# Two alternating sets of gated-DeltaNet preparation tiles, and norm and gate sums in another PSUM bank

### Which function is being tuned?

```python
def _l2norm(x):
    xf = x.astype(F32)
    return xf * lax.rsqrt(jnp.sum(xf * xf, axis=-1, keepdims=True) + EPS)

def _causal_conv_silu(xc, w):
    T = xc.shape[1] - (CONV_W - 1)
    y = xc[:, 0:T] * w[0]
    for i in range(1, CONV_W):
        y = y + xc[:, i:i + T] * w[i]
    return jax.nn.silu(y)

def _ab_layer(x, norm_g, w_in, sink, conv_w, a_log, dt_bias, onorm, w_out, k_buf, v_buf, conv_buf, s0, lead):
    h = _rmsnorm(x, norm_g)
    proj = jnp.einsum('btd,de->bte', h, w_in)
    qa, ka, va, za, xb, zb, bb, ab = _split(proj, AB_SIZES)
    ...
        oa = _swa_prompt(qa, ka, va, sink)
    ...
    c = _causal_conv_silu(xc, conv_w.astype(xb.dtype))
    qb, kb, vb = _split(c, (B_KEY, B_KEY, B_VAL))
    qb = _l2norm(qb.reshape(Bn, T, B_HEADS, B_DK)) * (B_DK ** -0.5)
    kb = _l2norm(kb.reshape(Bn, T, B_HEADS, B_DK))
    vb = vb.reshape(Bn, T, B_HEADS, B_DV)
    beta = jax.nn.sigmoid(bb.astype(F32))
    g = -jnp.exp(a_log.astype(F32)) * jax.nn.softplus(ab.astype(F32) + dt_bias.astype(F32))
    ob, s_new = _gated_delta_chunked(qb, kb, vb, beta, g, s0, lead)
    ob = _rmsnorm(ob.astype(x.dtype), onorm) * jax.nn.silu(zb.reshape(Bn, T, B_HEADS, B_DV))
    oa = oa.reshape(Bn, T, A_WIDTH) * jax.nn.silu(za)
    mix = jnp.concatenate([oa, ob.reshape(Bn, T, B_VAL)], axis=-1)
    y = x + jnp.einsum('bte,ed->btd', mix, w_out)
```

### Which lines change?

stage_pre writes one of two sets of tiles, by the parity of the tile: the set of before, or a second one made of tiles that only layer 1 used (la, sp1, bc_sb, qdT1, kinvT1) and some new small ones. The one SiLU over q, k and v (1536 columns) becomes three of 512, and the one square of 1024 columns becomes two of 512. The sums of squares, which went to pA[3] and pA[4], go to pA[1], first q, then k in the same columns; the two gate sums, which went to pA[2], go to pA[1] as well. stage_gdn reads the set of its tile. The staging tiles of the last convolution rows are others.

```diff
+        v4 = lambda t_: t_[:, :].rearrange("p (c t) -> p c t", c=4)
+        sm = lambda nm_: sb(nm_, [128, 4])
+        PRE = [dict(cq=cacc[:, 0:4, :], ck=cacc[:, 4:8, :], cv=cacc[:, 8:12, :], qTn=qTn[:, :, :], kTn=kTn[:, :, :],
+                    beta=beta, gc=gc, ngc=ngc, egl=egl, edk=edk, bdk=bdk, gh1=gh1[:, :, :]),
+               dict(cq=v4(la), ck=v4(sp1), cv=v4(bc_sb), qTn=qdT1[:, :, :], kTn=kinvT1[:, :, :],
+                    beta=sm("beta_b"), gc=sm("gc_b"), ngc=sm("ngc_b"), egl=sm("egl_b"), edk=sm("edk_b"), bdk=sm("bdk_b"),
+                    gh1=v4(fn_bc[:, 0:512]) if False else sb("gh1_b", [128, 4, 128]))]
...
         def stage_pre(it):
...
+                S_ = PRE[it % 2]
+                C3 = [S_["cq"], S_["ck"], S_["cv"]]
+                qTn, kTn, beta, gc, ngc, egl, edk, bdk, gh1 = (S_[k_] for k_ in ("qTn", "kTn", "beta", "gc", "ngc", "egl", "edk", "bdk", "gh1"))
                 dma(vld[:], valid[it * 128:(it + 1) * 128, :])
                 for c in range(12):
-                    act(cacc[:, c, :], xbT[:, c, 0:128], AF.Copy, scale=convw[:, 0, c:c + 1])
+                    cc = C3[c // 4][:, c % 4, :]
+                    act(cc, xbT[:, c, 0:128], AF.Copy, scale=convw[:, 0, c:c + 1])
                     for i in range(1, 4):
-                        stt(cacc[:, c, :], xbT[:, c, i:i + 128], convw[:, i, c:c + 1], cacc[:, c, :], ALU.mult, ALU.add)
+                        stt(cc, xbT[:, c, i:i + 128], convw[:, i, c:c + 1], cc, ALU.mult, ALU.add)
                 cp(xbT2[(it + 1) % 2][:, :, 0:3], xbT[:, :, 128:131], eng=POOL)
-                act(cacc[:], cacc[:], AF.Silu)
-                act(sq[:], cacc[:, 0:8, :], AF.Square)
-                for c in range(8):
-                    mm(pA[3 + c // 4][:, (c % 4) * 128:(c % 4 + 1) * 128], ones_b[:], sq[:, c, :])
+                for g_ in range(3):
+                    act(C3[g_], C3[g_], AF.Silu)
+                act(sq[:, 0:4, :], C3[0], AF.Square)
+                act(sq[:, 4:8, :], C3[1], AF.Square)
                 for hh in range(2):
-                    act(rn[:, hh * 4:(hh + 1) * 4, :], pA[3 + hh][:], AF.Ln, bias=epsc[:])
+                    for c in range(4):
+                        mm(pA[1][:, c * 128:(c + 1) * 128], ones_b[:], sq[:, hh * 4 + c, :])
+                    act(rn[:, hh * 4:(hh + 1) * 4, :], pA[1][:], AF.Ln, bias=epsc[:])
                     act(rn[:, hh * 4:(hh + 1) * 4, :], rn[:, hh * 4:(hh + 1) * 4, :], AF.Exp, scale=-0.5)
-                stt(qTn[:], cacc[:, 0:4, :], 128.0 ** -0.5, rn[:, 0:4, :], ALU.mult, ALU.mult)
-                tt(kTn[:], cacc[:, 4:8, :], rn[:, 4:8, :], ALU.mult)
+                stt(qTn, C3[0], 128.0 ** -0.5, rn[:, 0:4, :], ALU.mult, ALU.mult)
+                tt(kTn, C3[1], rn[:, 4:8, :], ALU.mult)
...
-                mm(pA[2][:, 0:4], triu_f[:], gval[:])
-                mm(pA[2][:, 4:8], ones_f[:], gval[:])
-                cp(gc[:], pA[2][:, 0:4])
-                ts(ngc[:], pA[2][:, 0:4], -1.0, ALU.mult)
-                act(egl[:], pA[2][:, 4:8], AF.Exp)
-                tt(edk[:], pA[2][:, 4:8], gc[:], ALU.subtract)
+                mm(pA[1][:, 0:4], triu_f[:], gval[:])
+                mm(pA[1][:, 4:8], ones_f[:], gval[:])
+                cp(gc[:], pA[1][:, 0:4])
+                ts(ngc[:], pA[1][:, 0:4], -1.0, ALU.mult)
+                act(egl[:], pA[1][:, 4:8], AF.Exp)
+                tt(edk[:], pA[1][:, 4:8], gc[:], ALU.subtract)
...
         def stage_gdn(it):
+            S_ = PRE[it % 2]
+            cv = S_["cv"]
+            qTn, kTn, beta, gc, ngc, egl, edk, bdk, gh1 = (S_[k_] for k_ in ("qTn", "kTn", "beta", "gc", "ngc", "egl", "edk", "bdk", "gh1"))
             Gb, Vb, Kb, Qb = pA[2], pA[3], pA[3], pA[4]
...
-                P.op(PE, lambda e, h=h: e.transpose(out=Vb[:, h * 128:(h + 1) * 128], in_=cacc[:, 8 + h, :], identity=ident_f[:]),
-                     reads=names(cacc[:, 8 + h, :], ident_f), writes=names(Vb))
+                P.op(PE, lambda e, h=h: e.transpose(out=Vb[:, h * 128:(h + 1) * 128], in_=cv[:, h, :], identity=ident_f[:]),
+                     reads=names(cv[:, h, :], ident_f), writes=names(Vb))
...
-            tt(qdT4[:], qTn[:], egcb4[:], ALU.mult)
+            tt(qdT4[:], qTn, egcb4[:], ALU.mult)
```

More of the change, by code:

```diff
@@ L705, in build_nc, with cstp2 @@
         memset(kTa[2][:], 0.0); memset(vtok[2][:], 0.0)
-        cstp = [la, sp1, bc_sb]
+        cstp = [ebT, einvT, edec]
+        v4 = lambda t_: t_[:, :].rearrange("p (c t) -> p c t", c=4)
[5 more added lines that the diff above has]
+                    gh1=v4(fn_bc[:, 0:512]) if False else sb("gh1_b", [128, 4, 128]))]
         bkA = [pA[0], pA[5]]
+        def cstp2(j_):
+            t_ = cstp[j_]
+            return t_[0:3, :, :].rearrange("p c t -> p (c t)") if j_ < 2 else t_[0:3, :]
         def stageA(it):
@@ L745, in stageA @@
                         if c % 4 == 3:
-                            cp(cstp[(c - 3) // 4][0:3, :], pA[0][0:3, :])
+                            cp(cstp2(c // 4), pA[0][0:3, :])
                     for j_ in range(3):
-                        dma(pconv[:, j_ * 512:(j_ + 1) * 512], cstp[j_][0:3, :], eng=POOL)
+                        dma(pconv[:, j_ * 512:(j_ + 1) * 512], cstp2(j_), eng=POOL)
         def stage_swa(it):
@@ L778, in stage_pre @@
         def stage_pre(it):
-                xc = xt[it % 2]
                 sza, szb, kvg, qTa, xbT = sza2[it % 2], szb2[it % 2], kvg2[it % 2], qTa2[it % 2], xbT2[it % 2]
-                vcur, vprev = vtok[it % 3], vtok[(it + 2) % 3]
-                kcur, kprev = kTa[it % 3], kTa[(it + 2) % 3]
+                S_ = PRE[it % 2]
+                C3 = [S_["cq"], S_["ck"], S_["cv"]]
+                qTn, kTn, beta, gc, ngc, egl, edk, bdk, gh1 = (S_[k_] for k_ in ("qTn", "kTn", "beta", "gc", "ngc", "egl", "edk", "bdk", "gh1"))
```

### Where does the old version spend its time?

How to read it: one execution, slowest core, us unless ns; L and a number is a source line. 1 busy time by engine, 2 the same in 40 slices (tenths; PEclk the granted TensorE clock), 3 DMA queues, 4 the chain that set the end, 5 groups by cost and what they waited for, 6 DMA issues and landing times.

```text
span 8960.0 us, 125022 instructions; the slowest of 8 cores (8875.8 to 8960.0 us)
## 1 busy us (share of the span) xinstructions
PE 5500.2 (61%) x36020; PEld 3221.9 (36%) x36020; DVE 4248.1 (47%) x11866; ACT 4188.1 (47%) x9488; POOL 485.0 (5%) x962
## 2 busy tenths in 40 slices
PE   2466666666666666666666643666666666665555
PEld 0244444444444444444444421333333333332332
DVE  3456666666666666666666643222222222222222
ACT  1355555555555555555555521433433343444443
POOL 4000000000000000000000021000000000000000
PEclk6566776677767677677666655666666666677777
DMA  5100000000000000000000023000000000000000
GB/s 143 33 15 15 15 15 15 15 15 15 15 15 15 15 15 15 15 15 15 15 15 15 15 71 99 24 19 19 19 22 22 19 19 20 23 19 21 22 19 22
DMA packets 177630, 218.61 MB, mean 24 GB/s; under 512 B 37552, under 2 KB 139760, under 8 KB 176914
## 3 DMA queue, kind: packets, MB, share of 16 engines
q1 hardware_dynamic: 153922, 126.36, 5.0%
q0 software_dynamic: 23040, 84.24, 2.5%
HBM read 128.61 MB, written 84.23 MB: 24 GB/s over the span
## 4 chain that ended last, share of the span: by engine, by line
PE 36%; DVE 20%; ACT 20%; issue 17%; DMA 4%; POOL 1%; DVEq 1%; ACTq 1%; SPq 0%; POOLq 0%
PE p_pA L338 32%; PE p_pTb L342 4%; ACT L352 4%; DVE s_cacc L368 3%; DVE s_otmp L368 2%; ACT s_cacc L352 2%; DVE s_mix L356 2%; ACT s_p_sb L352 2%; DVE s_s_sb L356 2%; ACT s_otmp L352 1%; DVE s_nmrow L364 1%; ACT s_xbT L373 1%; DVE s_mrow L385 1%; DVE s_x1t L368 1%; POOL s_Wall L364 1%
## 5 line engine op out<-in xcount | busy, mean ns | idle before, releaser
L338 PE MATMUL p_pA<-s_hT,s_Wall 128*128 128x128 bf16 (+1 forms) x11224 | 1414.7, 264 | 237.1 <-DVE s_xbT L375 134.5
L338 PEld LDWEIGHTS p_pA<-s_hT,s_Wall 128*128 128x128 bf16 (+1 forms) x11224 | 1001.4, 118 | 346.2 <-issue 324.5
L338 PE MATMUL p_pA<-s_Wall,s_hT 128*128 128x512 bf16 (+2 forms) x2984 | 968.5, 410 | 195.0 <-POOL s_Wall L364 157.3
L352 ACT ACT_TABLE_LOAD x661 | 848.1, 1283 | 484.0 <-PE p_pA L338 201.6
L338 PE MATMUL p_pA<-s_Wall,s_mixT 128*128 128x512 bf16 (+1 forms) x2112 | 754.1, 536 | 162.8 <-ACT s_mixT L373 162.8
L368 DVE SCALAR_TENSOR_TENSOR s_cacc<-s_xbT,s_convw,s_cacc 128x128 f32<-128x128 f32 x2340 | 719.2, 347 | 144.6 <-ACT s_cacc L352 72.6
L352 ACT ACTIVATE s_p_sb<-s_s_sb,s_nmrow 128x256 bf16<-128x256 f32 x520 | 264.9, 509 | 601.7 <-DVE s_nmrow L364 600.9
L342 PE MATMUL p_pTb<-s_ident_b,s_mix 128*128 128x128 bf16 (+1 forms) x1056 | 221.3, 261 | 512.3 <-DVE s_mix L356 510.1
L338 PEld LDWEIGHTS p_pA<-s_Wall,s_mixT 128*128 128x128 bf16 (+1 forms) x2112 | 262.3, 129 | 613.8 <-issue 569.1
L342 PE MATMUL p_pTb<-s_ident_b,s_p_sb 128*128 128x128 bf16 (+1 forms) x1056 | 268.5, 262 | 338.5 <-ACT s_p_sb L352 299.1
L338 PEld LDWEIGHTS p_pA<-s_Wall,s_hT 128*128 128x128 bf16 (+1 forms) x2984 | 299.7, 104 | 457.1 <-issue 374.8
(11 more groups left out here) (387 smaller groups left out, 12045.1 us busy)
## 6 DMA issues: line engine op xcount, KB each, us to landing
s_xt<-xp SPq DMA_DIRECT2D x65, 512.0 KB, 3.8
x1d<-s_x1t POOLq DMA_DIRECT2D x65, 512.0 KB, 4.6
s_xt<-x1d SPq DMA_DIRECT2D x65, 512.0 KB, 3.2
yp<-s_x1t POOLq DMA_DIRECT2D x65, 512.0 KB, 2.9
s_xt<-w1t SPq DMA_DIRECT2D x10, 512.0 KB, 4.0
s_x1t<-w1t SPq DMA_DIRECT2D x10, 512.0 KB, 3.9
s_xt<-w0f SPq DMA_DIRECT2D x9, 512.0 KB, 4.1
s_gh<-sdn SPq DMA_DIRECT2D x16, 256.0 KB, 3.2
```

The costliest lines, as they stand in the source:

```text
L338: P.op(PE, lambda e: e.matmul(out, lhsT=lhsT, rhs=rhs, start=start, stop=stop), reads=names(lhsT, rhs), writes=names(out))
L352: P.op(eng, lambda e: e.activation(out=out, in_=in_, func=func, **kw), reads=names(in_, bias, scale), writes=names(out, accum))
```

### How fast was the old version?

| | |
|---|---|
| time, median of 3 runs (lowest to highest) | 8918.97 us (8884.7 to 8921.13) |
| the profiled execution, time and span of its slowest core | 8961.07 us, 8960.0 us |
| busy in the span: PE, DVE, ACT | 61%, 47%, 47% |
| busy of 1000 us of layer 0 (3000 to 4000 us): PE, DVE, ACT | 664.63, 643.04, 552.84 us |
| granted TensorE clock in that stretch | 0.71 |
| layer 0's tiles / reload of weights / layer 1's tiles | about 250 to 5200 / 5200 to 5600 / 5600 to 8960 us |
| norm matmul on sq, mean of one | 220 ns |
| logarithm of the norm, 128x512, mean of one | 685 ns |
| gate matmul (4 columns), mean of one | 239 ns |

### What was expected?

Layer 0 was taken as bound by a chain of latencies, 76.4 us a tile, not a full engine. Dm 2.8 us earlier less 1.3 us for a table load: net 1.5 us times 65, about 98 us; 8825 us, likely 8650 to 9020.

### Did it help?

The kernel now needs 10.5% more time.

The changed kernel takes 9834.45 us (median of 9 runs, 9819.59 to 9941.91) against 8910.21 us for the kernel before (median of 10): a ratio of 1.1047, with a 95% interval of 1.1023 to 1.1071. It is 10.5% slower.

A forecast was written before the change was run, and what follows sets the result against it.

The forecast's parts named there:

- the worst case that was named: Layer 0: SiLU's q and k parts both land among exponentials, four more loads a tile, 5.1 us against 2.8: 9070 us; slower 0.28.
- attention starts 5.5 us later, and this should stay off the path: Layer 0: attention shares the gates' and norms' bank, starts some 5.5 us later, but last scores precede the delta rule's end by 13 us.
- The term of the gain: Layer 0, decay matrix: its G matmuls no longer wait for the cumulative gates in their bank, so Dm comes 2.8 us earlier.
- The SiLU term: Layer 0, ScalarE: SiLU in three parts adds one or two pairs of table loads a tile; one load, 1.3 us, on the path.
- The second tile set frees little: Layer 0 preparation: the second set of tiles frees little, since the banks already ordered preparation behind the previous tile; no size given.

### Why was the prediction wrong?

The forecast was 8825 us, 1% faster. The measured time is 9834 us, 10.5% slower, outside the range and beyond the worst case that was named (9070 us).

**The main cause.** The change makes attention late, and a shared PSUM bank makes the delta rule wait for it. Attention and the delta rule of a tile both transpose through the bank pTb[1]. The program keeps all accesses to a bank in recorded order, and the eight attention heads are recorded among the delta rule's five transposing steps. So a late head delays the delta rule, which is the path from tile to tile. With the transposes of attention moved out of that bank, and everything of the change kept, the kernel took 9013.91 us, 1.4% over the kernel before instead of 10.5%. The same move in the kernel before gave only 2.05% (8714.81 us). So about two thirds of the loss (3.5% are left of 10.5%) need the common bank; where the other third is spent was not tested. The trace shows the wait itself: in the changed kernel the matrix N, with which the delta rule starts its inverse, was ready at 3107.91 us; its transposes waited for attention's second copy out of the bank and began at 3114.38 us, 6.5 us later. Before, they began 0.15 us after N.

**The two delays, each measured alone.** The move of the norm and gate sums into pA[1], attention's own bank, alone cost 5.4% (9370.06 us): it holds back the first head. The second tile set with the SiLU in three parts alone cost 6.8% (9498.15 us), and 458 of those 613 us went away when the three parts and the squares were held together behind the last convolution (9040.34 us). Here the first head starts on time and the heads fall behind one after another: the last scores came 51.2 to 52.8 us after x1t, the sum of the output projection and the tile's input, instead of some 46. The two do not add up (12.2% against 10.5%). That both reach the path through the common bank is argued from the traces; the bank was taken out of the whole change only, not out of each part.

**The step that failed: "attention starts 5.5 us later, and this should stay off the path".** The size was short, and the conclusion false. Attention's first scores came on average 6.6 us after the end of x1t with the bank move alone and 10.6 us in the changed kernel, against 0.6 us before. The argument for slack compared the last scores (3077.80 us) with the end of the delta rule (3091.05 us), 13 us later. That gap is no slack: the last head is recorded beside the delta rule's fifth transposing step, and the gap is what the delta rule still has to do from there. The distance from an operation to the end of its tile says when it ran, not what waits for it. In the changed kernel the first transposed k was used 15.4 us after x1t instead of 8.8, and the delta rule from there on took 56.5 us instead of 50.5 (means of the tiles near 3000 to 4000 us).

**The term of the gain was right in kind.** The forecast had the decay matrix Dm 2.8 us earlier, since its matmuls no longer wait for the gate sums in their bank. With the bank move alone Dm came 4.9 us after x1t on average instead of 7.5: 2.6 us earlier. In the changed kernel it came 1.1 us later than before, because the cumulative gates gc took 7.2 us instead of the 4.3 us forecast. The sum had left out the table load ahead of the first logarithm (1.28 us, from 3094.78 us, behind the end of x1t at 3094.04 us); the kernel before has one in the same place (from 3032.39 us). And between the two logarithms ScalarE did the input norm of a later tile (1.06 us, after a wait of 0.83 us for its transfer). Even where Dm was earlier, the tile took longer (82.7 us against 75.6 with the bank move alone): the transposes of k and N go through the common bank, behind the late heads.

**The SiLU term was too small.** One or two more pairs of table loads a tile was right: 8 loads a tile instead of 6 in the changed kernel, and 10 in the kernel that has the tile set and the SiLU split but the old banks. But one load, 1.3 us, was put on the path. That kernel lost 613 us, 9.4 us a tile; holding the parts together took away 3.2 loads a tile, 4.1 us at 1.28 us each, and gave back 458 us, 7.0 us a tile. More than the loads themselves goes onto the path, because parts and loads stand in the queue in front of attention's exponentials and of the gated norm: from the copy of the delta rule's output to the gated norm's logarithm it took 5.0 us instead of 2.7, with a SiLU, a square and a load in between. Where attention does not share its transposing bank, they weigh much less: with attention's transposes in its own bank the whole change, bank move included, and 10 loads a tile, cost 3.5% (9013.91 us against 8714.81 us for the kernel before with the same move). The Trainium skill, ScalarE: Activation LUTs, section "What ACT_TABLE_LOAD costs", gives 1283 ns for a load, and the trace agrees (1283 ns).

**The second tile set frees little: nothing measured speaks against it.** With the old banks and the SiLU parts held together the kernel with two sets was 1.8% slower than the kernel before (9040.34 us), so no gain showed. For the gate sums the reason given fits: they stood behind the output projection of the tile before in pA[2], and stand behind it in pA[1]. The norm sums did not: they stood in pA[3] and pA[4], behind the delta rule of the tile before, and only the move put them behind the output projection. The bank that was to be free was not; attention used it.

**A rival that was not removed.** In the changed kernel's chain of waits the load of the input tile follows x1t in every tile, and DMA's share rose from 4% to 7%. With a third input tile the kernel took 9820.45 us, as without; but there the load still started right behind x1t, DMA kept 6% of the chain, and a tile had 11 table loads instead of 8, so that time does not settle it. The changed kernel's own trace shows its direct cost: between the two logarithms the wait and the input norm take 1.9 us, of a loss of 15 us a tile. With the bank move alone ScalarE waited for this load 2.2 us in 1000, and 5.4% were lost all the same.

**What stays open.** The kernel with the second tile set, the old banks and the SiLU parts held together is still 1.8% slower than the kernel before. Its loss lies in every third tile (82 us and 8 table loads; the others take 76 us with 6 loads), and why was not tested. The list scheduler orders the engines anew for each kernel, so every figure here is that of an edit with the order that follows from it. The lower granted clock (0.69 to 0.59 in layer 0) makes matmuls longer, and its share was not measured alone. TensorE's part of the chain that ended last went from 36% of 8960 us to 34% of 9826 us; by these rounded shares it grew by some 100 of 866 us. The clock alone does not order the times: from 1000 to 5000 us it was 0.65 with the bank move alone, which lost 5.4%, and 0.64 in the changed kernel with attention's transposes moved, which lost 1.4%.

The Trainium skill, PSUM — Partial Sum Buffer, section "PSUM bank collisions raise a hardware error", has the rule that two engines' accesses to a bank are kept apart by semaphores whatever columns they use. No run here shows a collision; what the runs show is what the order costs that this kernel derives from whole banks.

### What carries over to other kernels?

Before a PSUM bank is called free, list all streams of work that use it, and then the other banks that these streams need: a delay travels on through every shared bank. A stream that ends early has no slack if another stream's operations are recorded between its own. Where two independent streams share a transposing bank, give one of them columns of a bank that it already holds; here that alone was worth 2%. Splitting an activation so that its first part starts earlier scatters its parts among other functions, so count the table loads and look at what stands behind them in the queue. And when an edit is meant to take a wait away, look in its trace whether the wait is gone before its time is read.

### What did the runs show of the hardware?

- The granted clock differed between the kernels: over layer 0 its mean, between the levels of 0.5 (1.2 GHz) and 1 (2.4 GHz), was 0.69 before, with PE busy 66% of the time, and 0.59 in the changed kernel, with PE busy 60%. The 128x128 projection matmul of layer 0 went from a mean of 270 ns to 302 ns with it. It did not simply follow the busy share: in the changed kernel with attention's transposes moved PE was busy 67% of the time from 1000 to 5000 us, at a clock of 0.64.
- In the kernel with the old banks a switch of table cost only its load where ScalarE had work waiting: a square ended at 3172.62 us, the load ran from 3172.64 us for 1.28 us, and the next activation began at 3173.94 us. The Trainium skill, ScalarE: Activation LUTs, section "What ACT_TABLE_LOAD costs", adds about 1380 ns of drain to a switch; these rows show none, and they decide here.
